# A decoder layer's prologue with its first work dealt anew among ScalarE, VectorE and GpSimd

**Profile.** How to read it: one execution, slowest core, us unless ns; L and a number is a source line. 1 busy time by engine, 2 the same in 40 slices (tenths; PEclk the granted TensorE clock), 3 DMA queues, 4 the chain that set the end, 5 groups by cost and what they waited for, 6 DMA issues and landing times.

```text
span 1241.6 us, 17772 instructions
## 1 busy us (share of the span) xinstructions
PE 1229.4 (99%) x6725; PEld 1054.2 (85%) x6725; DVE 843.6 (68%) x1611; ACT 635.3 (51%) x1201; POOL 88.3 (7%) x78
## 2 busy tenths in 40 slices
PE   7999999999999999999999999999999999999998
PEld 6998998899978998888978888888888888888887
DVE  4526988898879887899774643333788888884221
ACT  6616777678775868676775633223423222332110
POOL 1000001400042001400040000000000000000000
PEclk9999999999999999999999999999999999999999
DMA  8512321132212221132116623335233333334341
GB/s 243 162 34 66 86 60 47 48 105 63 63 44 74 80 67 54 51 102 61 54 40 219 222 86 93 93 97 179 64 102 96 91 102 102 88 101 136 102 128 42
DMA packets 185737, 116.34 MB, mean 94 GB/s; under 512 B 25933, under 2 KB 169909, under 8 KB 185653
## 3 DMA queue, kind: packets, MB, share of 16 engines
q1 hardware_dynamic: 182023, 108.86, 30.5%
q10 hardware_dynamic: 3630, 6.35, 1.4%
HBM read 106.80 MB, written 8.39 MB: 93 GB/s over the span
## 4 chain that ended last, share of the span: by engine, by line
PE 94%; DVE 3%; ACT 1%; issue 1%; ACTq 0%; DVEq 0%
PE g L609 16%; PE g L611 16%; PE g L610 16%; PE t L602 5%; PE g L650 5%; PE g L652 5%; PE g L651 5%; PE ob L800 3%; PE s L784 3%; PE s L959 2%; PE s L960 2%; PE s L958 2%; PE t L706 1%; PE s L881 1%; PE g L959 1%; PE g L958 1%
## 5 line engine op out<-in xcount | busy, mean ns | idle before, releaser
L1027 ACT ACTIVATE w_high<-wraw 128x1024 fp32r<-128x1024 f32 x175 | 185.2, 1059 | 279.6 <-DMA wraw<-in_ffn_w_up 135.6
L1551 DVE TENSOR_TENSOR w_low<-wraw,w_high 128x1024 fp32r<-128x1024 f32 x174 | 216.7, 1248 | 125.7 <-ACT w_high L1027 123.2
L609 PE MATMUL g<-hT_hi,w_high 128*128 128x512 f32 x360 | 158.3, 440 | 1.2 <-DVE hT_lo L1557 1.2
L650 PE MATMUL g<-w_high,hT_hi 128*128 128x256 f32 x512 | 151.7, 296 | 0.2 <-DVE w_low L1551 0.2
L652 PE MATMUL g<-w_high,hT_lo 128*128 128x256 f32 x512 | 144.7, 283 | 0.0
L651 PE MATMUL g<-w_low,hT_hi 128*128 128x256 f32 x512 | 144.6, 282 | 0.0
L611 PE MATMUL g<-hT_hi,w_low 128*128 128x512 f32 x360 | 141.1, 392 | 0.0
L610 PE MATMUL g<-hT_lo,w_high 128*128 128x512 f32 x360 | 140.9, 391 | 0.0
L609 PE MATMUL g<-h2T_hi,w_high 128*128 128x512 f32 x352 | 137.4, 390 | 0.1
L610 PE MATMUL g<-h2T_lo,w_high 128*128 128x512 f32 x352 | 137.0, 389 | 0.0
L611 PE MATMUL g<-h2T_hi,w_low 128*128 128x512 f32 x352 | 137.0, 389 | 0.0
(11 more groups left out here) (348 smaller groups left out, 2528.4 us busy)
## 6 DMA issues: line engine op xcount, KB each, us to landing
wraw<-in_w_in SPq DMA_DIRECT2D x152, 256.0 KB, 3.3
wraw<-in_ffn_w_up SPq DMA_DIRECT2D x88, 256.0 KB, 3.3
wraw<-in_ffn_w_down SPq DMA_DIRECT2D x44, 256.0 KB, 3.3
wraw<-in_w_proj_b SPq DMA_DIRECT2D x32, 256.0 KB, 3.2
yT_lo<-spill SPq DMA_DIRECT2D x6, 1024.0 KB, 10.4
spill<-piece_e ACTq DMA_DIRECT2D x16, 256.0 KB, 4.4
wraw<-in_w_proj_a SPq DMA_DIRECT2D x16, 256.0 KB, 3.2
wraw<-in_w_out SPq DMA_DIRECT2D x16, 256.0 KB, 3.3
```

Source lines behind the costliest of these rows:

```text
L609: nc.tensor.matmul(gb[par][:, :], w, hi, start=k == 0, stop=False)
L650: nc.tensor.matmul(out_, hT[0][:, k, cols], w, start=k == 0, stop=False)
L1027: nc.scalar.activation(whi[slot_of(u)][:, :, :], wraw[u % 2][:, :, :], ACT.Copy).then_inc(w_hi, 1)
L1551: V.tensor_tensor(wlo[slot_of(u)][:, :, :], wraw[u % 2][:, :, :], whi[slot_of(u)][:, :, :].bitcast(F32), ALU.subtract).then_inc(w_lo, 1)
```

**Timings so far.**

| what | before |
|---|---|
| median of 3 runs | 1243.58 us |
| the profiled execution's own span | 1241.6 us |
| TensorE matmul busy | 1229.4 us (99%) |
| VectorE busy | 843.6 us (68%) |
| ScalarE busy | 635.3 us (51%) |
| GpSimd busy | 88.3 us (7%) |
| mean granted clock of TensorE | 1.000 |

**Task.**

```python
def rms_norm(x, w):
    xf = x.astype(jnp.float32)
    y = xf * lax.rsqrt(jnp.mean(xf * xf, axis=-1, keepdims=True) + EPS)
    return (y * w.astype(jnp.float32)).astype(x.dtype)

# in the layer: h = rms_norm(x, norm1_w); u = h @ w_in, then split into
# q, k and v of three branches, gates, z, xBC, dt and the merge gates
```

**Change tried.** ScalarE runs a square of one column ahead of its DMA issues, on a cell that VectorE has set to zero, and so loads its table there; the first square of x waits for it. VectorE makes the two batches of roots without scaling a tile in between, and scales tile 3 alone; ScalarE scales tiles 0, 1 and 2. The first two weight tiles are split by GpSimd alone: a copy into the high part, then the subtraction. ScalarE takes up the third weight tile once both low parts are there.

```diff
@@ gpsimd
-            pool.wait_ge(w_hi, 2)
-            pool.wait_ge(w_lo, 1)
-            nc.gpsimd.tensor_tensor(wlo[1][:, :, :], wraw[1][:, :, :], whi[1][:, :, :].bitcast(F32),
-                                    ALU.subtract).then_inc(w_lo, 1)
+            for u in range(2):
+                pool.wait_ge(w_loaded[u], 32)
+                nc.gpsimd.tensor_copy(whi[u][:, :, :], wraw[u][:, :, :]).then_inc(w_hi, 1)
+                pool.wait_ge(w_hi, u + 1)
+                nc.gpsimd.tensor_tensor(wlo[u][:, :, :], wraw[u][:, :, :], whi[u][:, :, :].bitcast(F32),
+                                        ALU.subtract).then_inc(w_lo, 1)
@@ scalar
+            act.wait_ge(table_cell, 1)
+            seq.done(nc.scalar.activation(rstd[:, 0:1], stat[:, 0:1], ACT.Square))
             act.wait_ge(prow_zero, 1)
             for r0, src, n in rows_of(2):
                 act.dma_start(prow[r0:r0 + n, 2, :], src).then_inc(n_loaded, 16)
@@
                 if i:
                     act.wait_ge(sumsq, i)
+                else:
+                    seq.fence()
@@
+            x_scale(0)
             x_scale(1)
             t_wait(0)
             nc.scalar.activation(pcol[:, 2, :], tb[0][:, 0:P], ACT.Copy).then_inc(t_rel, 1)
-            hi(0)
             x_scale(2)
-            hi(1)
             act.wait_ge(t_rel, 1)
@@
+            act.wait_ge(w_lo, 2)
             hi(2)
@@ vector
+            V.memset(stat[:, 0:1], 0.0).then_inc(table_cell, 1)
             V.memset(prow[:, :, :], 0.0).then_inc(prow_zero, 1)
@@
                 rsqrt(rstd[:, cols], stat[:, cols], 2, 1.0 / D, last=x_rstd)
-                dve.wait_ge(x_rstd, pair + 1)
-                i = 3 * pair
-                V.tensor_scalar(xt[:, i, :], xt[:, i, :], rstd[:, i:i + 1], None, ALU.mult).then_inc(xn_ready[i], 1)
-
-            lo(0)
+            dve.wait_ge(x_rstd, 2)
+            V.tensor_scalar(xt[:, 3, :], xt[:, 3, :], rstd[:, 3:4], None, ALU.mult).then_inc(xn_ready[3], 1)
+
```

More of the change, by code:

```diff
@@ L266, in program @@
         p_loaded, c_loaded, cst_ready, pe_added = (sem(n) for n in ("p_loaded", "c_loaded", "cst_ready", "pe_added"))
-        const_ready, prow_zero = sem("const_ready"), sem("prow_zero")
+        const_ready, prow_zero, table_cell = sem("const_ready"), sem("prow_zero"), sem("table_cell")
         t_fill, t_rel = sem("t_fill"), sem("t_rel")
```

**After the run.** The kernel now needs 0.62% more time.

The changed kernel took 1251.33 us (median of 5 runs, 1250.94 to 1251.61), against 1243.58 us before: ratio 1.0062, with a 95% interval of 1.005 to 1.0075. That is 7.75 us slower; the profiled spans are 1241.6 and 1249.6 us.

What follows compares the result with a forecast made beforehand. TensorE, busy 99% of the span, was taken to bound the kernel. Roots 0.56 us earlier and ScalarE freed of weight conversion bring the first matmul 0.7 us forward, the table load nearly nothing: 1242.9 us, range 1242.0 to 1243.9.

Steps and rivals of the forecast that it cites:

- the side that had 2%: Whole kernel: slower than before by over 0.2% (2.5 us), given a chance of 0.02.
- the start of TensorE's first real product: Prologue: counts only by when TensorE's first real matmul starts, 16.79 us before, forecast near 16.1; everything behind moves with it.
- GpSimd's copy: Weight split in the prologue: nowhere in the trace before, estimated at 1.2 to 2.4 us, beside a subtract of 2.38 us.
- The first weight tile's low part: GpSimd's split: tile lands by 11.2 us, low part there at 14.8 to 16.0 us, just in time.
- The sum: Prologue: roots from about 10.15 us, tile 2 scaled from 12.5, hT_hi near 14.4, hT_lo near 15.2, matmul near 16.1.
- the unlikely case: GpSimd's copy takes say 4 us and roots are slowed too: matmul at 17.7 to 18 us, kernel 1244.7 us.
- The table load: ScalarE's start: 1.28 us, moved ahead of its DMA issues, gives nearly nothing; squares start at about the same time.
- the last tile of x: Prologue loads: lands at about 8.8 us, just ahead of its square at 8.97 us.
- The forecast gain of 0.7 us: First matmul near 16.1 instead of 16.79 us, from earlier roots and no weight conversion on ScalarE; kernel 0.7 us less.
- roots 0.56 us earlier: VectorE's second roots begin at about 10.15 us, no longer waiting for tile 0 of x to be scaled until 10.7.

**Why the prediction was wrong.**

**What held.** The forecast was 1242.9 us with 95% on no change beyond 0.2%; 1251.33 came, outside the range of 1242.0 to 1243.9 and on the side that had 2%. That the prologue counts by the start of TensorE's first real product held in part: the start moved from 16.79 to 22.91 us, 6.12 us, and that delay stayed to the end, but some 2 us more were lost right behind it at half clock. GpSimd's copy, guessed at 1.2 to 2.4 us, took 1.05 and its subtract 2.35, so GpSimd was a little faster than assumed. The first weight tile's low part was there at 15.1 us, within the forecast 14.8 to 16.0, and the product didn't wait for it.

**The step that failed.** The sum had the second batch of roots at its old 2.3 us, as if VectorE and GpSimd worked independently. They took 5.89 us, and the scaling of tile 3 behind them 2.73 instead of 0.75, because single instructions of VectorE lasted until the running one of GpSimd ended (15.14 against 15.12 us, 16.11 against 16.11). Slowed roots were named only as a side of the unlikely case, with 1244.7 us; the weight tile's landing near 11.2 us, inside the roots, stood in the same text and wasn't put together with them. With only the split of the two weight tiles moved to GpSimd the kernel took 1250.28 us; with the split given back and the rest of the change kept, 1243.19; with the same instructions and GpSimd held until tile 3 was scaled, 1243.22, all against 1243.0 before. **The main cause of the 7.75 us is the overlap of GpSimd's split with VectorE's roots and scaling.** It costs 3.56 us in the roots and 1.98 in the scaling; together with a start of the roots 0.29 us earlier, that makes tile 3 5.26 us late (19.08 against 13.82).

**Why the trace of before didn't warn.** There GpSimd's subtract ran from 15.25 to 17.63 us beside VectorE's hT_lo (the low part of the transposed channel tiles), which wasn't slowed: its three tiles took 2.07 us, as they did with GpSimd idle. But that instruction takes one source from PSUM, while the roots' small tensor-by-tensor instructions take both from SBUF and the scaling streams float32 from SBUF to SBUF. No run here changed the source alone. The Trainium skill, on its page "SBUF — State Buffer", section "Who interferes with whom", says that a VectorE instruction with two SBUF inputs contends with a GpSimd instruction that reads SBUF, that `tensor_scalar` in a 2-port mode does too, and that the one that comes second "fully blocks" for the whole instruction. The traces agree: 0.16 us became 2.20 us in the roots and 0.75 became 2.73 in the scaling. Laid over the times of the kernel before, that rule puts four GpSimd instructions, from 11.2 us on, over the rest of the roots and the scaling. ScalarE's scaling of tile 2 took 1.15 us beside GpSimd, as long as before.

**A second cost that wasn't in the sum.** TensorE waited 5.35 us for tile 3, and its granted clock fell in the wait and stood at 0.50 (1.2 GHz) from 20 to 25 us. Until 27.5 us a matmul took 0.43 us instead of 0.23. That cost 0.86 us ahead of the first product (3.83 us from tile 3's scaling to the product, 2.97 before) and 2.14 behind it (8.13 us instead of 5.99 to the next transposes). With 44 transposes of the identity in the wait the clock stayed at 1.00 and the kernel took 1248.14 us, 5.14 above its before of 1243.0. So 2.6 of the 7.75 us were this, or 3.2 by the two kernels' own times. The Trainium skill's page "TensorE: Matmul & The Clock Gate", section "What's actually happening", has the clock at one of two levels by how busy the engine has been, and the trace agrees with it (1.00 and 0.50).

**The table load.** It was said to gain nearly nothing, which holds for the time, but the reason given, that ScalarE's DMA issues would now stand behind it and the squares begin as late as before, doesn't. The issues start at 1.40 us, while the table load runs (0.80 to 2.08), and the first square starts at 4.42 instead of 5.25 us. It is the last tile of x that eats this up: it was forecast to land at 8.8 us, just ahead of its square, but the fourth square waits for it and starts at 9.24 us, against 8.97 before, and at 8.82 to 9.61 in the other kernels with the early table load. So the roots began at 10.42 us and not at the forecast 10.15.

**The forecast gain of 0.7 us** was never seen. It rested on ScalarE being free of the weight conversion and on roots 0.56 us earlier. Where the split was given back, the roots started 0.71 us earlier (10.00 us), but the conversions held ScalarE until 15.05; where GpSimd split after the scaling, its low part came last and the product started at 17.52, 0.73 us later than before. The time was then only 0.22 us above before, within its interval, so a gain of 0.7 us would have been hard to see in the time as well.

**What to carry to other kernels.**

Before work is moved to GpSimd, look at what VectorE does in the stretch where it will land, and count each VectorE instruction with two SBUF sources, and a float32 scaling from SBUF to SBUF, as held until the GpSimd instruction beside it ends. The one with a source in PSUM wasn't held here. A chain of short dependent instructions suffers most, since each may be held anew. A free engine isn't a free stretch: one wait that held GpSimd back took 7.5 us off, without any work less. And a wait of TensorE of several microseconds is to be priced with the half speed behind it as well: after 5.35 us of wait that was 2.6 to 3.2 us here.

**What the runs showed of the hardware.**

- VectorE's 0.16 us instructions on 128x2 values with two SBUF sources lasted up to 2.22 us beside GpSimd instructions of 128x1024 float32; hT_lo with a PSUM source kept its 2.07 us for three tiles beside GpSimd's subtract.
- GpSimd's conversion of 128x1024 float32 took 1.04 us, as long as ScalarE's (1.05 us); its subtract took 2.34 to 2.40 us, against VectorE's 1.22.
- With GpSimd's split alone, TensorE waited 6.79 us, its transposes behind that ran at half speed, and in the profiled run its first product was at full speed again; after the changed kernel's 5.35 us it stayed at half speed 4.6 us past the first product. What sets that difference wasn't tried.
- ScalarE's queue issued DMAs during a table load of 1.28 us.
